# Low halves of the output weights on VectorE, in groups between the steps of attention, instead of on GpSimd

### Which function is being tuned?

```python
h = rmsnorm(x, norm_g)
proj = h @ w_in                                   # 1024 -> 2832
...
y_attn = band_attention(q, k_all, v_all, sinks, q_pos0) * jax.nn.silu(ag)      # 512 columns
...
y_gla = rmsnorm(o, gla_g).reshape(B, L, GLA_VDIM) * jax.nn.silu(gg)            # 256 columns
...
y_conv = c * jax.nn.silu(cg)                                                   # 256 columns
...
y = jnp.concatenate([y_attn, y_gla.astype(y_attn.dtype), y_conv.astype(y_attn.dtype)], axis=-1) @ w_out
return x + y.astype(x.dtype), new_k, new_v, s_fin, new_conv
```

### What was edited?

The sixteen subtractions leave GpSimd, which keeps the three powers. VectorE's helper for low halves gets a plain subtraction for the output weights, without the gain, and is called in five groups: two units after the first GLA norm, two after the third output of attention, four after the fourth, four after the last GLA state, and four behind the last split of y. The order of all else stays.

```diff
--- before.py
+++ after.py
@@ -548,22 +548,8 @@
                 pool.wait_ge(o_ms, i + 1)
                 pool.tensor_tensor(orr[rows, at], oss[rows, at], mhalf[rows, at], ALU.pow).then_inc(o_rinv, 1)
 
-            def split_weights(ns):
-
-                pool.wait_ge(w_lo, IN_GROUPS * KT)
-                for n in ns:
-                    g, k = UNITS[n]
-                    hi, lo = weights(g, k, 0, WIDTHS[g])
-                    pool.wait_ge(w_hi, n + 1)
-                    pool.tensor_tensor(lo, wraw[:, n % W_RAW, 0:WIDTHS[g]], f(hi), ALU.subtract).then_inc(w_lo, 1)
-
-            split_weights(units(6)[0:4])
-            o_rms(0)
-            split_weights(units(6)[4:8])
-            o_rms(1)
-            split_weights(units(7)[0:2])
-            o_rms(2)
-            split_weights(units(7)[2:8])
+            for i in range(3):
+                o_rms(i)
 
         @block.scalar
         def _(act):
@@ -898,7 +884,10 @@
                     hi, lo = weights(g, k, 0, WIDTHS[g])
                     src = wraw[:, n % W_RAW, 0:WIDTHS[g]]
                     dve.wait_ge(w_hi, n + 1)
-                    dve.scalar_tensor_tensor(lo, src, gain[:, k:k + 1], f(hi), ALU.mult, ALU.subtract).then_inc(w_lo, 1)
+                    if g < IN_GROUPS:
+                        dve.scalar_tensor_tensor(lo, src, gain[:, k:k + 1], f(hi), ALU.mult, ALU.subtract).then_inc(w_lo, 1)
+                    else:
+                        dve.tensor_tensor(lo, src, f(hi), ALU.subtract).then_inc(w_lo, 1)
 
             def scale_key_weights(i):
                 ks = slice(i * KT // 2, (i + 1) * KT // 2)
@@ -1420,10 +1409,12 @@
             take_pT(2)
             gate_silu(6)
             o_norm(0)
+            split_weights(units(6)[0:2])
             softmax_norm(3)
             y_conv(0)
             gate_scale(7)
             y_attention(2)
+            split_weights(units(6)[2:4])
             o_sums(1)
             softmax_max(4)
             take_pT(3)
@@ -1431,6 +1422,7 @@
             y_conv(1)
             softmax_norm(4)
             y_attention(3)
+            split_weights(units(6)[4:8])
             o_norm(1)
             state(1)
             take_pT(4)
@@ -1441,9 +1433,11 @@
             split_y(2)
             o_norm(2)
             state(2)
+            split_weights(units(7)[0:4])
             y_gla(0)
             y_gla(1)
             split_y(3)
+            split_weights(units(7)[4:8])
             for m in range(KT):
                 add_residual(m)
```

### What did one profiled run look like?

How to read it: one execution, slowest core, us unless ns; L and a number is a source line. 1 busy time by engine, 2 the same in 40 slices (tenths; PEclk the granted TensorE clock), 3 DMA queues, 4 the chain that set the end, 5 groups by cost and what they waited for, 6 DMA issues and landing times.

```text
span 265.4 us, 3914 instructions; the slowest of 8 cores (255.9 to 265.4 us)
## 1 busy us (share of the span) xinstructions
PE 225.3 (85%) x1351; PEld 190.5 (72%) x1351; DVE 163.8 (62%) x382; ACT 117.4 (44%) x251; POOL 54.3 (20%) x65
## 2 busy tenths in 40 slices
PE   0644686999999999999999799699899996729994
PEld 0633666999699696886477549688778964729994
DVE  1102952187698699992916739369995878991311
ACT  1156842495356258532225302768938366300000
POOL 1006110040110041002200043210005483760000
PEclk9995595999999999999999979899999999557999
DMA  7999789769177298740000710026101422433024
GB/s 140 306 327 297 266 200 311 190 199 353 50 236 237 43 349 248 263 170 1 0 2 17 244 57 4 0 73 192 55 0 30 130 79 84 92 80 87 24 82 143
DMA packets 18228, 37.55 MB, mean 141 GB/s; under 512 B 3360, under 2 KB 7840, under 8 KB 18080
## 3 DMA queue, kind: packets, MB, share of 16 engines
q1 hardware_dynamic: 18208, 37.30, 45.9%
HBM read 35.82 MB, written 1.47 MB: 141 GB/s over the span
## 4 chain that ended last, share of the span: by engine, by line
PE 60%; DMA 18%; DVE 13%; ACT 4%; issue 3%; SPq 1%; ACTq 0%; DVEq 0%
PE J L1476 16%; PE J L1488 11%; PE S L1536 8%; PE J L1499 8%; DVE yl L1349 4%; DMA y<-xres 4%; DMA xr<-earlier_rows 4%; PE J L1782 3%; DMA wraw<-w_conv 3%; DMA wraw<-w_gla 3%; DMA xp<-earlier 2%; PE S L1724 2%; DVE wl L901 2%; PE T L1763 2%; PE T L1764 2%
## 5 line engine op out<-in xcount | busy, mean ns | idle before, releaser
L1499 PE MATMUL J<-wk,xp 128*128 128x144 f32 x224 | 35.5, 319 | 16.1 <-DMA xp<-earlier 16.1
L1499 PEld LDWEIGHTS J<-wk,xp 128*128 128x128 f32 x224 | 33.2, 216 | 17.3 <-issue 12.2
L1476 PE MATMUL J<-xh,wh 128*128 128x264 f32 (+2 forms) x112 | 37.1, 331 | 8.2 <-DVE wl L901 4.7
L901 DVE SCALAR_TENSOR_TENSOR wl<-wraw,const,wh 128x512 fp32r<-128x512 f32 (+2 forms) x48 | 31.7, 706 | 13.9 <-ACT wh L583 13.8
L583 ACT ACTIVATE wh<-wraw,const 128x512 fp32r<-128x512 f32 (+2 forms) x48 | 30.5, 680 | 10.5 <-DMA wraw<-w_conv 3.3
L1476 PE MATMUL J<-xh,wl 128*128 128x264 f32 (+2 forms) x112 | 34.8, 311 | 0.0
L1476 PE MATMUL J<-xl,wh 128*128 128x264 f32 (+2 forms) x112 | 34.8, 311 | 0.0
L1476 PEld LDWEIGHTS J<-xh,wh 128*128 128x128 f32 x112 | 22.8, 204 | 10.7 <-issue 7.0
L558 POOL TENSOR_TENSOR wl<-wraw,wh 128x512 fp32r<-128x512 f32 x16 | 21.4, 1368 | 35.9 <-ACT wh L583 35.9
L498 POOL TENSOR_TENSOR rinv<-msq,mhalf 128x1 f32<-128x1 f32 x14 | 9.2, 659 | 88.3 <-ACT junk L590 88.3
L1536 PE MATMUL S<-xr,kt 128*128 128x512 f32 x56 | 27.0, 627 | 0.0
(11 more groups left out here) (265 smaller groups left out, 433.5 us busy)
## 6 DMA issues: line engine op xcount, KB each, us to landing
xp<-earlier SPq DMA_DIRECT2D x14, 512.0 KB, 6.4
xr<-earlier_rows SPq DMA_DIRECT2D x14, 512.0 KB, 8.1
wraw<-w_out SPq DMA_DIRECT2D x16, 256.0 KB, 3.3
wraw<-w_conv SPq DMA_DIRECT2D x8, 256.0 KB, 11.4
wraw<-w_q SPq DMA_DIRECT2D x8, 256.0 KB, 5.6
wraw<-w_ag SPq DMA_DIRECT2D x8, 256.0 KB, 7.3
wraw<-w_gates SPq DMA_DIRECT2D x8, 256.0 KB, 3.7
xo<-window SPq DMA_DIRECT2D x2, 972.0 KB, 10.7
```

Of the source, the lines that this page charges most:

```text
L901: dve.scalar_tensor_tensor(lo, src, gain[:, k:k + 1], f(hi), ALU.mult, ALU.subtract).then_inc(w_lo, 1)
L1476: last = pe.matmul(bank[0:n, 0:xb - xa], w, x[:, k, xa:xb], start=(k == 0 and m == 0), stop=(k == KT - 1 and m == 2))
L1499: last = pe.matmul(bank[:, 0:KLR], xp[:, r % 2, k, :], wk[:, k, :], start=(k == 0), stop=(k == KT - 1))
```

### How fast was the old version?

| | |
|---|---|
| time, median of 3 | 267.41 us (266.69 to 268.55) |
| profiled execution: its time, its span on the slowest core | 267.19 us, 265.4 us |
| spans of the 8 cores | 255.9 to 265.4 us |
| TensorE matmul, busy | 225.3 us (85%) |
| VectorE, busy | 163.8 us (62%) |
| ScalarE, busy | 117.4 us (44%) |
| GpSimd, busy | 54.3 us (20%) |
| GpSimd's 16 subtractions (L558) | 21.4 us, 1368 ns each |
| the split of y, L1349, in the chain that ended last | 4% of the span |

### Did it help?

New time over old: 1.0072, so slower.

The change made the kernel slower: 268.99 us in the median of 20 runs (266.25 to 271.97), beside 267.14 us for the kernel before on the same chip. The ratio is 1.0072, 95% interval 1.0038 to 1.0105. The forecast was 265.4 us.

A forecast was written before the change was run, and what follows sets the result against it. Bound: attention's last steps, split of y, output products, then stores and residual loads. About 9.2 us removed, about 10 us of subtractions added, partly in waits; residual additions 2 us earlier, so 265.4 us, range 262.3 to 269.0.

The forecast's parts named there:

- GpSimd's subtractions did hold VectorE: At the splits of y on VectorE: stalls beside GpSimd's subtractions go away, about 7.4 + 1.8 = 9.2 us.
- Sixteen subtractions: Added to VectorE at 0.6 to 0.66 us each, about 10 us, some of it falling into existing waits.
- held as forecast: ScalarE's rounding of four units waits for a late subtraction and a load of about 3 us, to about 220.5 us.
- attention's fourth output slipped: Attention's last steps, behind ScalarE's hold, were to slip by 4 to 5 us.
- the split of 288 columns ended 1.8 us earlier: Split of y on VectorE, ahead of the attention blocks: to end at about 234.7 us instead of 237.1.
- the residual additions begin near 246 us instead of 247.9: Start of the last chain, with the last four subtractions on VectorE ahead of it: 2 us less.
- TensorE did go on into the attention blocks: Output products on TensorE: it was to enter the attention blocks without its gap before 237.15 us.
- The way to a slower end that was named: Output blocks at 0.22 us a product throughout instead of 0.13: 4 to 5 us back, 270 us; slower by over 1%: 0.16.

### Why was the prediction wrong?

- **What it got right.** GpSimd's subtractions did hold VectorE where it splits y, the input of the output products, into high and low halves. Without them the split of 288 columns takes 0.46 us in place of 7.91, and the pair ahead of it 1.58 in place of 3.47: 9.3 us, forecast 9.2. The Trainium skill's page SBUF — State Buffer, section "Who interferes with whom", says that a VectorE instruction with two SBUF inputs contends with a GpSimd one that reads SBUF; the trace agrees, 7.91 us beside GpSimd and 0.46 without. Sixteen subtractions cost 10.1 us, forecast about 10. ScalarE, which rounds the raw weights to high halves, was held as forecast: 5.5 us in the median of the cores, since a raw buffer is loaded again only when its subtraction is done, and attention's fourth output slipped by 4.63 us, forecast 4 to 5. So 9.3 us of stalls were traded for 10.1 us of subtractions and a slip, and the split of 288 columns ended 1.8 us earlier, forecast 2.4.
- **The step that failed: "the residual additions begin near 246 us instead of 247.9".** It looked at what VectorE and TensorE have to do before the first addition, and left out its other input. The residuals are loaded by the sync engine, which issues in order: the loads of the last weight units, which wait for low halves; sixteen small stores, 8.8 us; then the residuals. With the low halves late, the residual loads were issued 39.5 us after the first pointwise product of the convolution branch in place of 31.9, and the first addition waited for them on every core, from 2.3 to 4.2 us. It started 3.0 us later than before, not 2 earlier, and the stores and loads behind it take as long as before (from the first addition to the end of the last 14.6 us before, 14.5 after), so the end moved by 3.15 us in the two profiled executions, and by 0.72%, about 1.9 us, in the timings. With the small stores and residual loads in another order on that queue, and nothing else changed, the ratio went from 1.0072 to 1.0006 and the first addition started 2.84 us earlier. The same reordering of the kernel before measured 1.0012. The Trainium skill's page DMA: Bandwidth & Descriptors, section "Anatomy of one DMA — SWDGE (gpsimd) path", says that "any semaphore wait happens on the issuing sequencer before dispatch"; the sync engine's queue agrees: its last eleven loads of weights, held by subtractions, filled it from 209.83 to 237.10 us, and the first of the small stores behind them was issued at 237.15.
- **Terms that were mis-sized.** Without the queue's wait the first addition would not have come 2 us earlier, as forecast, but 0.2 later (39.50 us after that pointwise product, against 39.32 before). The last four subtractions, which GpSimd had done before the last split of y, took 2.3 us between that split and the addition (37.19 to 39.50 with the queue reordered), where TensorE alone had needed 1.2 (38.12 to 39.32). And TensorE did go on into the attention blocks of the output products without a gap, but not earlier: it started them 29.4 us after that product in the median of the cores, 0.8 later than before (28.7), though the split that they need ended 1.8 earlier. It was busy until then with the convolution blocks, at 0.24 us a product, 18 in 4.26 us on the slowest core. The granted clock was 0.50, the lower level of 1.2 GHz, from 220.5 to 231 us, and 0.53 from 231 to 237, where they ran; TensorE had stood still for 4.0 us before 220.5, behind ScalarE's hold, and for 3.0 us before its last step of attention. The attention blocks then ran faster than before, 0.13 us a product in place of 0.22, and 1.1 us of the 1.8 were left at the last split. No run isolates what the clock cost.
- **The way to a slower end that was named happened only in part.** It was that TensorE, idle during the slip, runs the output blocks slow throughout, for 4 to 5 us. The convolution blocks ran slow; the attention blocks ran at 0.13 us a product, and the granted clock from 237 to 243 us was 1.00. With the queue reordered the slip was the same and the kernel took as long as the one before (1.0006), so this alone did not make it slower.
- **The main cause of the outcome.** The change takes 9.3 us of stalls away and loses most of them through late low halves: the first four subtractions stand late on VectorE, and through the ring of five raw buffers this holds ScalarE for 5.5 us, and with it attention, and then puts back the last loads and the residual loads behind them. The subtractions behind attention's fourth output cost 2.5 us more ahead of the split of 288 columns, and 2.3 ahead of the first addition, where TensorE needed 1.2. With only those first four subtractions moved forward to where VectorE idled 2.2 us, all sixteen still on VectorE, ScalarE waited no more, and the kernel took 0.9872 of the time before (0.9816 to 0.9927) in place of 1.0072. The wait for the residual loads, about 3 us, is what turned a draw into a loss; it is still there in that kernel, 1.9 to 4.5 us on its cores. Both mends together were not run with all sixteen on VectorE.

### What carries over to other kernels?

Work that frees a buffer is due when the next load must start, not when its result is read: before it is moved to another engine, follow the ring from that instruction to the load, to the engine that reads the load, and to all that stands behind the load on the same queue. List every input of the instruction that starts the last chain, the transfers too, and who issues them behind what. Small stores that are ready early belong into the idle time of the queue, not between the last waiting load and a load that the end depends on.

### What did the runs show of the hardware that was not expected?

The issue of a small store took the sync engine's queue 0.45 to 0.6 us, so sixteen of them were a wall of 8.8 us, while their 8 to 64 KB took 1.6 to 3.4 us to land. The stall of VectorE beside GpSimd was the length of GpSimd's whole run of subtractions, six of them back to back (7.91 us against 7.38), not that of one. On core 1, where GpSimd paused for 0.16 us after five (6.14 us), the split took 6.68 us.
